# Chunk 0 of three feed-forward parts by seven block products, with its weight sums made ahead

## What was changed

Part F = 0 stays as it was. In the parts F = 1, 2 and 3 chunk 0 also goes through `split_gate_up`, which is cut in two: its first product, and the other six. The first product of chunk 1 is issued ahead of chunk 0's turning. The weight sums of chunk 0 are issued on VectorE by `early_sums`: for F = 1 and 3 behind attention and ahead of `leave`, for F = 2 at the end of part 1, ahead of its `leave`. The gate rows of the odd parts (two matrix products over 128x512, four passes) move from between attention and `turn_h` to the end of the part, in front of the last down projection, and `gate_coef`, which turns them into the factors of the residual, moves from the part's start on VectorE to its end.

```diff
@@ -2864,7 +2864,7 @@
                             if i == KD - 1:
                                 m.then_inc(gu.sem, 1)
 
-                def split_gate_up(F, j):
+                def split_gate_up(F, j, first):
                     s, n = ffn_slot(F, j), split(F, j)
                     low, high = up_slot(s, 0), up_slot(s, 1)
 
@@ -2873,18 +2873,26 @@
                             m = mm(ps[:, bank, 0:S], left(k), right(k), start=first and k == 0, stop=k == 3, skip_group_check=True)
                         return m
 
-                    if j == 1:
-                        if F % 2:
-                            pe.wait_ge(coefd.sem, 3 * (F // 2) + 3)
-                        pe.wait_ge(combd.sem, 4 * (F + 1))
-                    pe.wait_ge(wgu[s].sem, 32 * nth(F, j))
-                    product(4, lambda k: hT[:, k, 0:P], lambda k: low[:, k, :], True).then_inc(prods.sem, 1)
+                    if first:
+                        if j == 0:
+                            for k in range(4):
+                                wait_h(3 * (F // 2) + 2 * (F % 2), k)
+                        elif j == 1:
+                            pe.wait_ge(silu.sem, 2 * NCH * F + 1)
+                        pe.wait_ge(wgu[s].sem, 32 * nth(F, j))
+                        product(4, lambda k: hT[:, k, 0:P], lambda k: low[:, k, :], True).then_inc(prods.sem, 1)
+                        return
+                    fresh = j == (1 if F == 0 else 0)
                     pe.wait_ge(tsum.sem, 4 * n + 2)
+                    if fresh:
+                        pe.wait_ge(combd.sem, 4 * F + 2)
                     product(5, lambda k: combined_k(1, k), lambda k: sums[:, 1, k, :], True).then_inc(prods.sem, 1)
-                    if j == 1:
-                        pe.wait_ge(hid.sem, 2 * NCH * F + 2)
+                    if F == 0 and j == 1:
+                        pe.wait_ge(hid.sem, 2)
                     product(6, lambda k: combined_k(0, k), lambda k: sums[:, 0, k, :], True).then_inc(prods.sem, 1)
                     pe.wait_ge(tsum.sem, 4 * n + 3)
+                    if fresh:
+                        pe.wait_ge(combd.sem, 4 * F + 4)
                     pe.wait_ge(hid.sem, 2 * NCH * F + 2 * j)
                     product(7, lambda k: combined_k(2, k), lambda k: high[:, k, :], True).then_inc(prods.sem, 1)
                     pe.wait_ge(kept.sem, n + 1)
@@ -2927,15 +2935,21 @@
 
                 def feed_forward(F):
                     l, f = divmod(F, 2)
-                    gate_up(F)
+                    if F == 0:
+                        gate_up(F)
+                    else:
+                        split_gate_up(F, 0, True)
+                        split_gate_up(F, 0, False)
                     for j in range(1, NCH):
-                        split_gate_up(F, j)
+                        split_gate_up(F, j, True)
+                        if F and j == 1:
+                            turn_hidden(F, 0)
+                        split_gate_up(F, j, False)
                         down_(F, j - 1)
                         turn_hidden(F, j)
-                    if f == 0:
-                        pe.wait_ge(weighted.sem, KD * PARTS * (l + 1))
-                        for c in range(2):
-                            gate_row(4 + c, 3 * l, c)
+                    pe.wait_ge(weighted.sem, KD * PARTS * (l + 1))
+                    for c in range(2):
+                        gate_row(4 + c, 3 * l + 2 * f, c)
                     down_(F, NCH - 1)
 
                 def projection(l):
@@ -3050,8 +3064,6 @@
                     turn_h(3 * l + 1)
                     projection(l)
                     attention(l)
-                    for c in range(2):
-                        gate_row(4 + c, 3 * l + 2, c)
                     turn_h(3 * l + 2)
                     feed_forward(2 * l + 1)
                     if l == 0:
@@ -3125,10 +3137,11 @@
 
                 def feed_forward(F):
                     l, f = divmod(F, 2)
-                    for n in range(2):
-                        act.wait_ge(gu.sem, 2 * NCH * F + n + 1)
-                        run(sgf[:, 0, n, :], ps[:, 6 + n, 0:S], ACT.Silu).then_inc(silu.sem, 1)
-                    for j in range(1, NCH):
+                    if F == 0:
+                        for n in range(2):
+                            act.wait_ge(gu.sem, n + 1)
+                            run(sgf[:, 0, n, :], ps[:, 6 + n, 0:S], ACT.Silu).then_inc(silu.sem, 1)
+                    for j in range(0 if F else 1, NCH):
                         n = split(F, j)
                         act.wait_ge(prods.sem, 6 * n + 1)
                         run(first_of, ps[:, 4, 0:S], ACT.Copy).then_inc(kept.sem, 1)
@@ -3309,9 +3322,6 @@
 
                 def feed_forward(F):
                     l, f = divmod(F, 2)
-                    if f:
-                        for c in range(2):
-                            gate_coef(3 * l + 2, 4 + c, c)
                     E = 3 * l + 2 * f
                     dve.wait_ge(settled.sem, 1)
                     dve.wait_ge(outa.sem, 4 * (E + 1))
@@ -3321,12 +3331,13 @@
                     done(dve, v.tensor_tensor(combined(1), combined(0), tokens[0, 0], ALU.subtract), combd)
                     done(dve, v.tensor_tensor(combined(2), tokens[0, 0], tokens[1, 0], ALU.subtract), combd)
                     done(dve, v.tensor_tensor(combined(3), tokens[0, 1], combined(1), ALU.subtract), combd)
-                    three_sums(F, 1)
-                    last_sum(F, 1)
-                    for n in range(2):
-                        dve.wait_ge(silu.sem, 2 * NCH * F + n + 1)
-                        v.tensor_tensor(hff[:, 0, n, :], sgf[:, 0, n, :], ps[:, 6 + n, S:2 * S], ALU.mult).then_inc(hid.sem, 1)
-                    for j in range(1, NCH):
+                    if F == 0:
+                        three_sums(F, 1)
+                        last_sum(F, 1)
+                        for n in range(2):
+                            dve.wait_ge(silu.sem, n + 1)
+                            v.tensor_tensor(hff[:, 0, n, :], sgf[:, 0, n, :], ps[:, 6 + n, S:2 * S], ALU.mult).then_inc(hid.sem, 1)
+                    for j in range(0 if F else 1, NCH):
                         n = split(F, j)
                         dve.wait_ge(kept.sem, n + 1)
                         dve.wait_ge(prods.sem, 6 * n + 2)
@@ -3355,9 +3366,15 @@
                                 done(dve, v.tensor_scalar(o, x[:, 0, :], cond[:, 1, 0, 0:1], None, ALU.mult), weighted)
                                 for k in range(1, KD):
                                     done(dve, v.scalar_tensor_tensor(o, x[:, k, :], cond[:, 1, k, 0:1], o, ALU.mult, ALU.add), weighted)
-                    if f == 0:
-                        for c in range(2):
-                            gate_coef(3 * l, 4 + c, c)
+                    for c in range(2):
+                        gate_coef(3 * l + 2 * f, 4 + c, c)
+                    if F == 1:
+                        early_sums(2)
+
+                def early_sums(F):
+
+                    three_sums(F, 0)
+                    last_sum(F, 0)
 
                 def projection(l):
                     cols = cols_of[l]
@@ -3468,6 +3485,7 @@
                     enter(3 * l + 1)
                     projection(l)
                     attention(l)
+                    early_sums(2 * l + 1)
                     leave(3 * l + 1)
                     enter(3 * l + 2)
                     feed_forward(2 * l + 1)
```

More of the change, by code:

```diff
@@ L2707, in split @@
         def split(F, j):
-            return F * (NCH - 1) + j - 1
+            return F * NCH + j - 1
         def proj_slot(l, u):
```

## What the kernel has to compute

```python
def swiglu(h, w_gate, w_up, w_down):
    return (jax.nn.silu(h @ w_gate) * (h @ w_up)) @ w_down

def second_block(x, c, ...):
    c_act = jax.nn.silu(c)
    for l in range(DEPTH):                       # DEPTH = 2
        mod = (c_act @ ada_w[l] + ada_b[l])[:, None, :]
        sh1, sc1, g1, sh2, sc2, g2, sh3, sc3, g3 = jnp.split(mod, N_MOD, axis=-1)
        h = rmsnorm_2(x, norm_pre[l, 0]) * (1.0 + sc1) + sh1
        y = swiglu(h, ffn_w_gate[l, 0], ffn_w_up[l, 0], ffn_w_down[l, 0])    # D_FF = 2816
        x = x + 0.5 * g1 * rmsnorm_2(y, norm_post[l, 0])
        h = rmsnorm_2(x, norm_pre[l, 1]) * (1.0 + sc2) + sh2
        y = hybrid_mixer(h, ...)
        x = x + g2 * rmsnorm_2(y, norm_post[l, 1])
        h = rmsnorm_2(x, norm_pre[l, 2]) * (1.0 + sc3) + sh3
        y = swiglu(h, ffn_w_gate[l, 1], ffn_w_up[l, 1], ffn_w_down[l, 1])
        x = x + 0.5 * g3 * rmsnorm_2(y, norm_post[l, 2])
    return x
```

## Baseline

| what | value |
|---|---|
| time, median of 3 runs | 3982.2 us (3977.15 to 3984.38) |
| the profiled execution: its time, its span | 3987.73 us, 3985.9 us |
| PE busy, share of the span | 3562.8 us, 89% |
| DVE busy, share of the span | 2652.7 us, 67% |
| granted TensorE clock, mean | 0.941 |
| the four turnings of a chunk's hidden values (L2902) | 0.60 us |
| 128x256 operation of VectorE on PSUM (L3333 to L3345) | 0.42 us |
| second block in the trace | from about 2800 us to the end |

### Profiler output for the unedited kernel

One profiled execution on the slowest core, in us unless ns is written; L12 is line 12 of the kernel. 1 busy time (PEld: TensorE's weight loads), 2 busy tenths in 40 slices (PEclk: granted clock), 3 DMA queues, 4 the chain that ended last, 5 costly groups with the idle time before them and its releaser, 6 DMA issues. The chain is left out here.

```text
span 3985.9 us, 42057 instructions
## 1 busy us (share of the span) xinstructions
PE 3562.8 (89%) x14850; PEld 2607.1 (65%) x14850; DVE 2652.7 (67%) x5204; ACT 753.7 (19%) x1998; POOL 602.2 (15%) x521
## 2 busy tenths in 40 slices
PE   8989998799899889999997876765999999999999
PEld 4678887577687778776784333222677677777676
DVE  3654777878888767777648886777683533683543
ACT  3531216400000000005212112100101301101301
POOL 0000000023232223220003444454000000000000
PEclk9999999899999999999998898777999999999999
DMA  4566546799999999992567999999993354793343
GB/s 177 165 174 190 158 127 194 256 392 417 416 408 392 398 408 412 417 409 97 152 200 297 417 419 380 423 422 405 302 326 119 116 175 145 261 309 116 138 158 116
DMA packets 492971, 1096.67 MB, mean 275 GB/s; under 512 B 21700, under 2 KB 347332, under 8 KB 425958
## 3 DMA queue, kind: packets, MB, share of 16 engines
q1 hardware_dynamic: 381640, 503.78, 37.7%
q0 software_dynamic: 73728, 536.90, 32.8%
q10 hardware_dynamic: 37408, 53.48, 3.8%
HBM read 1078.35 MB, written 15.73 MB: 274 GB/s over the span
## 5 line engine op out<-in xcount | busy, mean ns | idle before, releaser
L1821 PE MATMUL ps<-hT,wring 128*128 128x256 f32 x2048 | 488.3, 394 | 68.1 <-DMA wring<-in_v_tab 41.3
L1821 PEld LDWEIGHTS ps<-hT,wring 128*128 128x128 f32 x2048 | 395.4, 197 | 154.5 <-issue 68.2
L1812 PE MATMUL ps<-hT,wring 128*128 128x256 f32 x2048 | 472.3, 384 | 1.0 <-DMA wring<-in_u_first 0.9
L1812 PEld LDWEIGHTS ps<-hT,wring 128*128 128x128 f32 x2048 | 385.4, 191 | 77.5 <-DMA wring<-in_u_first 28.7
L2297 PE MATMUL ps<-pairs,diag 128*128 128x512 f32 x520 | 290.8, 721 | 123.8 <-ACT diag L2393 123.8
L1886 POOL DMA_INDIRECT first_pairs<-in_uv_first_rows,eid x170 | 191.2, 1125 | 1126.9 <-DVE eid L1373 649.7
L2912 PE MATMUL ps<-wring,hff 128*128 128x512 f32 x704 | 309.5, 593 | 1.7 <-ACT hff L3142 1.7
L2297 PEld LDWEIGHTS ps<-pairs,diag 128*128 128x128 f32 x520 | 117.8, 234 | 294.1 <-ACT diag L2393 154.2
L2873 PE MATMUL ps<-wring,hT 128*128 128x256 f32 x1280 | 289.5, 380 | 0.0
L2355 POOL DMA_INDIRECT pairs<-in_uv_second,eid x172 | 205.9, 1197 | 487.1 <-DVE eid L1373 280.2
L2088 DVE CUSTOM_DVE_ANT_0 first_pairs<-first_pairs,htok 128x1024 f32<-128x1024 f32 x170 | 208.2, 1225 | 100.0 <-DMA first_pairs<-in_uv_first_rows,eid 98.2
(11 more groups left out here) (453 smaller groups left out, 5342.3 us busy)
## 6 DMA issues: line engine op xcount, KB each, us to landing
wring<-in_u_first SPq DMA_DIRECT2D x128, 512.0 KB, 14.6
wring<-in_v_tab SPq DMA_DIRECT2D x128, 512.0 KB, 11.2
room<-in_ada_w ACTq DMA_DIRECT2D x32, 1536.0 KB, 8.7
wring<-in_ffn_w_gate SPq DMA_DIRECT2D x44, 1024.0 KB, 5.5
wring<-in_ffn_w_up SPq DMA_DIRECT2D x44, 1024.0 KB, 8.1
wring<-in_ffn_w_down SPq DMA_DIRECT2D x44, 1024.0 KB, 5.2
wring<-in_w_in SPq DMA_DIRECT2D x72, 512.0 KB, 6.6
wring<-in_w_mod SPq DMA_DIRECT2D x32, 1024.0 KB, 5.7
```

The lines of the kernel that those rows point to most:

```text
L1812: m = nc.tensor.matmul(ps[:, 4 + e % 2, 0:S], uslot[:, e % 3, k, :], hT[:, k, S:2 * S], start=k == 0, stop=k == KD - 1)
L1821: m = nc.tensor.matmul(ps[:, n // 2, (n % 2) * S:(n % 2 + 1) * S], vslot[:, e % 2, n * P:(n + 1) * P], act_[:, e % 3, :], start=e == 0 and ...
```

## Measured

The kernel needs nearly the same time, 0.22% more.

The changed kernel takes 3988.18 us in the median of 22 runs (3981.46 to 3995.15); the kernel before took 3979.45 us in 22 runs beside it (3972.43 to 3987.33). The ratio is 1.0022, with a 95% interval of 1.0016 to 1.0027: 8.7 us slower, between 6.4 and 10.7.

A forecast was written before the change was run, and what follows sets the result against it. TensorE was taken to bound the feed-forward parts, through its work and the holes at their borders. Costs of 3.5 + 3.6 + 0.9 us, less a little for overlaps, made about 7 us (0.18%) slower: 3989 us, range 3982 to 3996.

The forecast's parts named there:

- The three terms of the forecast: At the parts' borders: later starts 3.5 us, sums of part 2 3.6 us, gate rows 0.9 us.
- overlaps: Across the three costs: a little taken off their sum, leaving about 7 us.
- The weight sums ahead of part 1's leave: End of part 1: four sums of 1.225 us follow the factors, so part 2 begins about 3.6 us later.
- The starts: Start of parts 1 to 3: each about 1.2 us later on balance, 3.5 us for three.
- what was said of them: Chunk 0: seven products take 56 passes, not 64, about 1.7 us less per part.
- this hole: Chunk 0, before its second product: TensorE waits about 1.4 us for two token sums after ScalarE's last block.
- Chunk 1's first product and the wait behind it: Before chunk 0's turning: VectorE's last steps end some 0.7 us after the next first product.
- a changeover: At chunk 0's turning: some 0.2 us per part, added to 0.6 us of turning.
- The sums of parts 1 and 3: Before parts 1 and 3: sums lie under the second token tile's projection and are free.
- The dearer case of the forecast: Chunk 1 of each part: late sums also hold it up, 2 us more apiece, 3996 us in total.
- The gate rows at the end: Ahead of the last down projection: about 0.9 us at part 3's end; in part 1 within the 3.6 us.
- The step that was mis-sized: Before the last down projection: gate rows of 1.88 us fill a wait of only 0.84 us, costing about 0.9 us.

## Looking back

### Why the prediction was nearly right, and what it left out

**The outcome and its cause.** The kernel became 8.7 us slower (ratio 1.0022, 1.0016 to 1.0027), because seven block products save less at a part's start than they bring with them, and because the new weight sums of part 2 stand in VectorE's queue in front of the leave of part 1. A part's start here is the stretch from the first transposition of its input h to the second product of chunk 1; the leave of part 1 runs from the last turning of hidden values to the first transposition for part 2. Three things are shown with a number. Moving those sums ahead of the factors, into a wait of 6.79 us, shortened the leave of part 1 from 16.79 to 13.81 us: 2.98 us. At full clock a part's start takes 19.91 us with seven products (two starts, with those sums moved and products that nobody reads in TensorE's waits) and 18.84 us with the plain chunk (one start): 1.07 us each, 3.2 us for three if the third is like them. Moving the gate rows alone, with chunk 0 plain, lengthened the leave of part 1 by 0.63 us and the end of the kernel by 0.61 us. That is 7.4 us. The rest, 1.3 us, is within the interval of the timing (6.4 to 10.7 us); the clock, below, can account for it but is not shown to.

**The time.** Forecast were 3989 us, the measured 3988.2 us lie next to it, inside 3982 to 3996. Part of that is luck: the forecast started from 3982.2 us, the median of three runs, and 22 runs put the kernel before at 3979.45 us. As a difference the forecast was 6.8 us, the measurement 8.7 us. The three terms of the forecast, 3.5, 3.6 and 0.9 us, add up to 8.0 us, and it took about 1 us off for overlaps; the traces show none, since the stretches follow each other and their differences add. The chances, 0.55 for a change within 0.2% and 0.41 for slower, were on the edge, and so is the result: 0.22%, with an interval that holds 0.2%.

**The weight sums ahead of part 1's leave, forecast at 3.6 us: right.** The stretch grew by 3.62 us. The forecast had the leave's first step begin 9.6 us after the last turning of hidden values (3391.5 less 3381.94), and it began after 9.53 us (3383.89 less 3374.36). By the runs 2.98 us of it are the sums and 0.63 us the gate rows, which the forecast had counted together. The cost was avoidable: directly ahead of the factors VectorE idles for 6.79 us, long enough for all four sums at 1.225 us. That could have been worked out from the trace before, where VectorE was idle from 3376.75 to 3386.16 us and the last turning, which the gate rows now follow, stands at 3381.94. The order within the queue decided, not the work.

**The starts, forecast at 1.2 us each: right at equal clock.** At full clock it is 1.07 us. The seven products do what was said of them: chunk 0 takes 12.27 us where the plain one took 13.89 us, 1.62 us less (forecast 1.7). Its first product begins 1.46 us later, since it waits for all four blocks of h that it reads, where the plain one began with the first; the forecast had put this hole, at 1.4 us, behind a first product that goes block by block. An earlier first product would have gained nothing here, as the second one needs VectorE's token sums: in a start at full clock the second of these sums ended at 3174.35 us and the second product began at 3174.49. Chunk 1's first product and the wait behind it, 0.57 us for VectorE, take 0.73 us more than that product alone (forecast 0.7). Chunk 0's turning takes 0.50 us; the forecast had 0.6 us for it and 0.2 us for a changeover that no run shows.

**The sums in other places.** The sums of parts 1 and 3, forecast as free under the projection of the second token tile, were free: from the last projection to the turning of h it is 18.18 and 18.17 us before, 18.17 us both times after. The dearer case of the forecast, late sums that also hold up chunk 1 by 2 us in each part (which gives 3995 us rather than the 3996 stated), did not occur: from the second product of chunk 1 to the last turning of hidden values parts 1 and 3 take 191.76 us before and after. All that is seen of it is the 0.57 us for which chunk 0's turning waits, with chunk 1's last weight sum ahead in VectorE's queue.

**The gate rows at the end, forecast at 0.9 us: a little too much.** They cost 0.62 us. The step that was mis-sized subtracted a wait of 0.84 us from the rows' 1.88 us. A merged row's duration includes the last pass running out; the next operation begins 1.72 us after the first of the four (3971.07 to 3972.79), and the down projection now begins 2.16 us after the turning, not 1.44 us: 0.72 us later.

**What the forecast left out: the clock.** It priced every pass at 0.22 us. In the profiled execution of the changed kernel the start of part 2 grew by 2.41 us and that of part 3 by 1.95 us, against 0.84 us in part 1, where the granted clock was at half for about as long before and after. Around part 2 the clock stood at half until after 3400 us, through 3.75 us of a first product that takes 1.97 us otherwise; part 3's start had run at full clock before and did not after. Against the starts at full clock (18.84 us plain, 19.91 us with seven products) the three starts were 0.74, 1.12 and 0.00 us longer before and 0.51, 2.46 and 0.88 us longer after. By this estimate 2.0 us of that one execution's difference are the clock.

Not all of it need go with the seven products. The gate rows had filled a part of TensorE's wait ahead of part 3; without them the idle time is 4.20 us, not 2.48, and with the rows moved alone and chunk 0 plain part 3's start also grew, from 18.84 to 20.24 us. Nor does the idle time alone decide: in the profiles of the six kernels the clock was at half for some stretch of the start in all ten starts behind 4.20 us or more, and in five of the eight behind less, among them four of the six behind 2.48 or 2.49 us. That part 3's start ran at full clock before may thus be luck of that one execution.

How much of it the change brings on average stays open. The same instructions with the same 4.20 us wait, at the start of part 3, took 20.79 us in the changed kernel and 22.27 us in the one with the sums moved, and TensorE's windows there differ in the clock and in what follows from it. Columns: stretch in us, its length, TensorE's busy time and operations, granted clock, DMA share, GB/s. First the changed kernel, then the other:

```profile
3758.00:3762.00 4.00, 3.60 (x16) 0.62 1.07 359
3762.00:3765.30 3.30, 1.97 (x8) 0.95 1.09 369
3765.30:3770.00 4.70, 4.53 (x21) 1.00 0.32 125
```

```profile
3755.50:3759.50 4.00, 3.72 (x16) 0.50 1.07 360
3759.50:3762.80 3.30, 2.07 (x5) 0.50 1.09 371
3762.80:3767.50 4.70, 4.70 (x18) 0.79 0.32 126
```

Keeping TensorE busy with products that nobody reads, in its waits ahead of the turnings, did not settle it: with that alone the three starts took 23.26, 21.49 and 21.99 us, with the sums moved as well 19.91, 19.91 and 21.98 us. The Trainium skill's page "TensorE: Matmul & The Clock Gate" says in its section on the HAM clock gate that the number of slow products at the start of a kernel varies from run to run of the same kernel. The two executions of part 3's start above, inside a kernel, vary likewise: the eight passes of its first product took 1.97 us in one and 3.75 us in the other. One profile per kernel gives a range for a start with seven products, 19.91 to 23.26 us, but no mean.

### What to carry to other kernels

A saving in matrix work at the start of a stage has to be set against what fed the stage before: the plain chunk took its input block by block and covered 8 to 11 us of VectorE's preparation (token and weight sums, in the odd parts the factors too), and here an algorithm with fewer products that needs sums of the whole input first gave back 2.7 us (1.46, 0.73 and 0.50) for 1.6 us saved. Work made "ahead" of a stage is free only if it lies in an idle stretch of its own engine; put in the queue one place too late it cost 2.98 us, one place earlier nothing (the leave took 13.81 us, and 13.80 us without such sums). A short stretch behind a wait should be compared at equal granted clock, or over several executions, before a microsecond of it is explained.

### What was not expected of the hardware

The same code behind the same wait of TensorE (4.20 us) had the clock at half for a short while in one execution (0.62, then 0.95 of full) and through the whole of the first product in another (0.50, 0.50, then 0.79), which is worth 1.5 us. And products that nobody reads, put into the wait ahead of the turnings for part 2, kept the turnings at full clock (1.09 us for eight) but not the first real product behind them, 3.62 us where it takes 1.97 us at full clock.
